# The last norm's final half-root: square root and reciprocals in place of logarithm and exponential

### What does this kernel compute?

```python
def rms_norm_2(x, gain):
    x32 = x.astype(F32)
    y = x32 * lax.rsqrt(jnp.mean(jnp.square(x32), axis=-1, keepdims=True) + EPS)
    return (y * gain.astype(F32)).astype(x.dtype)

def second_block(...):
    ...
        h = rms_norm_2(x, norm_mlp[l])
        x = x + jnp.square(jax.nn.relu(h @ w_up[l])) @ w_down[l]
    return rms_norm_2(x, norm_final)
```

### What does the change do?

For the last half (h = 0) ScalarE takes one square root of mean plus epsilon, from PSUM into `rstd`. VectorE then takes the reciprocal twice: from `rstd` into PSUM, ahead of its first scaling, and from `rstd` into `rstd` in place, between its first and its second scaling; GpSimd waits for the second. The other half keeps logarithm and exponential; its function is only rewritten without the branch on h.

```diff
-            def half_root(h, count):
+            def second_root():
 
                 after("stats_done")
-                act.activation(rstd[:, HALVES[h]], sums_at[h], ACT.Ln, scale=1.0 / D, bias=eps[:, :]) \
+                act.activation(rstd[:, HALVES[1]], sums_at[1], ACT.Ln, scale=1.0 / D, bias=eps[:, :]) \
                     .then_inc(S["half_root"], 1)
-                act.wait_ge(S["half_root"], 2 * count - 1)
-                if h == 0:
-                    act.activation(sums_at[0], rstd[:, HALVES[0]], ACT.Exp, scale=-0.5).then_inc(S["half_root"], 1)
-                act.activation(rstd[:, HALVES[h]], rstd[:, HALVES[h]], ACT.Exp, scale=-0.5).then_inc(S["half_root"], 1)
+                act.wait_ge(S["half_root"], 1)
+                act.activation(rstd[:, HALVES[1]], rstd[:, HALVES[1]], ACT.Exp, scale=-0.5).then_inc(S["half_root"], 1)
+
+            def first_root():
+
+                after("stats_done")
+                act.activation(rstd[:, HALVES[0]], sums_at[0], ACT.Sqrt, scale=1.0 / D, bias=eps[:, :]) \
+                    .then_inc(S["half_root"], 1)
...
                 if i == ITEMS + 10:
-                    half_root(1, 1)
+                    second_root()
...
             half_square(15)
-            half_root(0, 2)
+            first_root()
...
+            dve.wait_ge(S["half_root"], 3)
+            dve.reciprocal(sums_at[0], rstd[:, HALVES[0]]).then_inc(S["half_root"], 1)
             dve.wait_ge(S["half_root"], 4)
-            for k in DVE_OUT:
+            for i, k in enumerate(DVE_OUT):
+                if i == 1:
+                    dve.reciprocal(rstd[:, HALVES[0]], rstd[:, HALVES[0]]).then_inc(S["half_root"], 1)
                 last_scale(k, 0)
```

### What did one profiled run look like?

How to read it: one execution, slowest core, us unless ns; L and a number is a source line. 1 busy time by engine, 2 the same in 40 slices (tenths; PEclk the granted TensorE clock), 3 DMA queues, 4 the chain that set the end, 5 groups by cost and what they waited for, 6 DMA issues and landing times.

```text
span 2430.4 us, 31585 instructions
## 1 busy us (share of the span) xinstructions
PE 2378.7 (98%) x11548; PEld 1874.8 (77%) x11548; DVE 1620.9 (67%) x2013; ACT 1066.6 (44%) x1630; POOL 941.9 (39%) x528
## 2 busy tenths in 40 slices
PE   9999999999999999999999999999999999999997
PEld 6888648887777777777788777788877888788885
DVE  6999884467657466475766555445687777638985
ACT  5556572335544555456442333223353444444334
POOL 2899912332222222222233111222345455465554
PEclk9999999999999999999999999999999999999999
DMA  3111153221111111111032111221126666876773
GB/s 136 44 43 52 65 186 113 78 86 52 45 40 40 40 40 44 40 40 40 27 110 67 49 39 34 81 70 44 52 113 153 151 155 160 223 295 234 274 251 122
DMA packets 112228, 238.76 MB, mean 98 GB/s; under 512 B 42472, under 2 KB 45416, under 8 KB 112104
## 3 DMA queue, kind: packets, MB, share of 16 engines
q1 hardware_dynamic: 73152, 216.28, 27.3%
q10 hardware_dynamic: 38952, 20.76, 3.8%
HBM read 184.44 MB, written 46.27 MB: 95 GB/s over the span
## 4 chain that ended last, share of the span: by engine, by line
PE 81%; DVE 8%; ACT 3%; POOL 3%; issue 3%; DMA 1%; ACTq 0%; SPq 0%; DVEq 0%; POOLq 0%
PE ps_A L873 24%; PE ps_B L873 23%; PE ps_B L1378 8%; PE ps_A L1378 7%; PE ps_C L1378 4%; PE ps_D L1378 2%; POOL ta L795 1%; PE ps_C L893 1%; PE ps_B L966 1%; PE ps_B L1119 1%; PE ps_C L1011 1%; POOL accp L795 1%; PE ps_D L1104 1%; PE ps_D L1092 1%; PE ps_D L893 1%
## 5 line engine op out<-in xcount | busy, mean ns | idle before, releaser
L769 POOL CAST w_hi<-w_raw 128x1024 fp32r<-128x1024 f32 x98 | 107.9, 1101 | 1098.2 <-PE ps_A L873 476.9
L762 POOL TENSOR_TENSOR w_lo<-w_raw,w_hi 128x1024 fp32r<-128x1024 f32 x124 | 304.5, 2456 | 49.6 <-ACT w_hi L1518 41.8
L838 POOL TENSOR_TENSOR down_w_lo<-d_raw,down_w_hi 128x512 fp32r<-128x512 f32 x112 | 178.1, 1611 | 142.4 <-ACT down_w_hi L2215 142.4
L873 PE MATMUL ps_A<-HA_hi,w_hi 128*128 128x512 f32 x640 | 202.0, 397 | 3.7 <-POOL w_lo L762 2.1
L873 PE MATMUL ps_B<-HA_hi,w_hi 128*128 128x512 f32 x640 | 202.0, 397 | 1.4 <-POOL w_lo L762 1.4
L873 PE MATMUL ps_A<-HA_lo,w_hi 128*128 128x512 f32 x640 | 197.6, 390 | 0.0
L873 PE MATMUL ps_B<-HA_lo,w_hi 128*128 128x512 f32 x640 | 197.5, 390 | 0.0
L873 PE MATMUL ps_A<-HA_hi,w_lo 128*128 128x512 f32 x640 | 197.4, 390 | 0.0
L873 PE MATMUL ps_B<-HA_hi,w_lo 128*128 128x512 f32 x640 | 197.4, 390 | 0.0
L873 PEld LDWEIGHTS ps_A<-HA_hi,w_hi 128*128 128x128 f32 x640 | 117.3, 188 | 35.2 <-issue 9.9
L873 PEld LDWEIGHTS ps_A<-HA_hi,w_lo 128*128 128x128 f32 x640 | 120.2, 188 | 25.5
(11 more groups left out here) (489 smaller groups left out, 5932.6 us busy)
## 6 DMA issues: line engine op xcount, KB each, us to landing
w_raw<-w_dram SPq DMA_DIRECT2D x124, 512.0 KB, 3.2
d_raw<-w_dram SPq DMA_DIRECT2D x64, 512.0 KB, 4.4
t_raw<-u_dram SPq DMA_DIRECT2D x56, 512.0 KB, 5.8
a_raw<-w_dram SPq DMA_DIRECT2D x32, 512.0 KB, 7.6
u_dram<-b SPq DMA_DIRECT2D x56, 256.0 KB, 4.9
u_dram<-t SPq DMA_DIRECT2D x48, 256.0 KB, 7.0
X<-x_dram SPq DMA_DIRECT2D x16, 512.0 KB, 6.8
d_raw<-w_dram SPq DMA_DIRECT2D x32, 256.0 KB, 3.0
```

The costliest lines, as they stand in the source:

```text
L762: pool.tensor_tensor(w_lo[q][:, :, :], w_raw[q][:, :, :], w_hi[q][:, :, :].bitcast(F32), ALU.subtract).then_inc(S[f"w_ready{q}"], 1)
L769: pool.tensor_copy(w_hi[q][:, :, :], w_raw[q][:, :, :]).then_inc(S["w_rounded"], 1)
L838: pool.tensor_tensor(lo[:, :, :], d_raw[i % 3][:, down_parts(x), :], hi[:, :, :].bitcast(F32), ALU.subtract).then_inc(S["down_split"], 1)
L873: op = pe.matmul(AB[b][:, cols], wt[:, w0 + k, :], act[:, k, cols], start=(first and k == ks[0] and step == 0), stop=(last and k == ks[-1] ...
```

### How long did it take before?

| | before |
|---|---|
| device time, median of 3 runs | 2431.43 us (2430.79 to 2431.85) |
| profiled execution: its own time / span | 2432.2 us / 2430.4 us |
| TensorE busy | 2378.7 us (98%) |
| VectorE busy | 1620.9 us (67%) |
| ScalarE busy | 1066.6 us (44%) |
| GpSimd busy | 941.9 us (39%) |
| mean granted TensorE clock | 0.996 |

### What happened to the run time?

Change in run time: +0.17%.

| | before | changed |
|---|---|---|
| device time, median of 11 runs each | 2431.57 us | 2435.59 us (2434.89 to 2437.53) |
| ratio, 95% interval | | 1.0017, 1.0009 to 1.0025 |
| profiled execution: its own time / span | 2432.2 / 2430.4 us | 2434.89 / 2433.1 us |
| tail: start of the root's table load to the end of the span | 11.98 us | 16.61 us |

The changed kernel is 4.0 us slower, and its interval lies above 1. The timeline of the changed kernel from 2416 us to the end answers to the earlier trace rows; the idle time before an instruction is in brackets.

The account below looks back on a forecast made before the run. TensorE was taken to bound the kernel until the last column sums, then a serial tail. The first scaling 1.5 us later and the other five 3.3 us more gave +4.8 us: 2436.3 us, range 2435.0 to 2438.0.

Parts of the forecast that it names:

- The price of a long reciprocal: VectorE, last half: each 128x512 reciprocal takes 3.37 us, estimated from small ones at 6.3 ns a column.
- The other way out: VectorE's tail: a long reciprocal costs about what a scaling does (0.66 us), giving a time of about 2431 us.
- What ScalarE saves: ScalarE's tail: the second table load and the exponential before VectorE's start go, 2.0 us together.
- The first scaling, 1.5 us later: VectorE's tail: after the first reciprocal, the first scaling starts at about 2423.93, 1.5 us later than before.
- The second reciprocal, 3.3 us more for the other five scalings: VectorE, between first and second scaling: pushes the other five by 3.3 us more, ending about 2431.25 instead of 2426.45.
- The end follows VectorE: End of kernel: transfers follow VectorE's order and GpSimd is ready before it, so the end shifts by +4.8 us.
- The first table load: Start of ScalarE's tail: the load at 2418.42 is covered by the column sums, and the first pass keeps its place.
- Slower, or within 0.2%: Whole kernel: chances 0.52 slower, 0.45 within 0.2%, 0.03 faster; the shift was put at just about 0.2%.

### Why was the prediction right?

It forecast 2436.3 us, and the change measured 2435.59 us in the first 11 runs and 2437.05 us in 11 later ones (1.0017, 1.0009 to 1.0025, and 1.0020, 1.0011 to 1.0029). The cause is as it said: two reciprocals of 128x512 on VectorE, 3.36 and 3.35 us, stand on the chain of work that ends the kernel, and ScalarE gives back only 1.9 us of them. The tail, from the start of the last root's table load to the end of the span, went from 11.98 to 16.61 us.

- **The price of a long reciprocal.** In the prediction it was drawn from small ones: 166 ns for 2 columns, 254 ns for 16, so 6.3 ns a column and 3.37 us for 512. Measured: 3.361 and 3.347 us, 6.3 ns a column again. Eight more of them ahead of the first made the tail 27.10 us longer, 3.39 us each with the gap behind. The other way out, that a long reciprocal costs what a scaling does (0.66 us), is refuted by this. The Trainium skill says, in "VectorE: DVE Perf Modes", section "First, the fixed hardware budget", that the reciprocal is an iterated divide with a repeat count of 8; the page gives no time for it, and no run here shows how its repeats map to the 6.3 ns.
- **What ScalarE saves.** Forecast: 2.0 us, the second table load and the exponential, of which the sum took 1.9, with VectorE starting 0.1 us behind ScalarE's pass. Measured: VectorE's first work starts 2.09 us after the start of the root's table load, where it was 3.99 us, so 1.90 us. 1.29 us of it is the load alone: with both reciprocals left out and a second pass of ScalarE kept, the tail was 10.69 us, 1.29 us shorter than before. The Trainium skill's "ScalarE: Activation LUTs", section "Table sets: the hidden batching unit", says that Ln followed by Exp needs one load, as one set holds both; the trace of before disagrees, with a load of 1.28 us between the two, and that load is what the change saves most by.
- **The first scaling, 1.5 us later.** Measured 1.49 us.
- **The second reciprocal, 3.3 us more for the other five scalings.** Measured 3.27 us. With a copy of 0.68 us in its place the tail was 2.58 us shorter (14.03 us) and the median time 2433.56 us, so the second reciprocal isn't covered by the first tile's transfer.
- **The end follows VectorE.** VectorE ended 4.66 us later and the span's end 4.63 us later in the tail, against a forecast of 4.8 us. About 0.1 us of the difference is in the five last scalings: 3.28 us in all against 3.38 us before. GpSimd was ready 0.6 us ahead of VectorE, where 0.8 us was forecast.
- **The first table load.** The text took it as covered by the column sums. By the profile it ends last, by 0.12 us: the load at 2419.70 us, the sums, in the row below, at 2419.58 us (an end that the profile models). It is the same 0.12 us in the changed kernel, so the sum doesn't change.

```profile
2418.45 1.13 PE L1452 MATMUL ps_C<-squares,ones 128*128 128x512 f32 x2 [1.44 <-ACT squares L2229]
```

- **Slower, or within 0.2%.** The text gave 0.52 to slower by over 0.2% and 0.45 to within it, and said that a tenth of a microsecond decides. The two ratios, 1.0017 and 1.0020, lie within or on that line, and no interval settles it; all 22 runs against all 38 of before, like the tail alone, give 4.63 us, or 0.19%. So the side that the text gave a little more to didn't come out clear of the line, and which side a set of runs falls on is chance. That both medians came within 0.8 us of the forecast is in part luck too. What the forecast had no term for is the scatter ahead of the tail: the changed kernel's median differed by 1.5 us between two sets of 11 runs, while its tail agreed to 0.01 us.

### What carries over to other kernels?

Where one engine's passes follow another's to the end of the kernel, price a swap of operations by columns, not by their number: a reciprocal on VectorE at 6.3 ns a column costs five scalings of the same size, and at 512 columns it takes more than a table load of 1.28 us to pay for one. If two engines need the same result in two places, compute it once and copy it; here the copy took 0.68 us where the second reciprocal took 3.35 us, though the kernel with the copy was still 1.7 us above before (2433.56 against 2431.86 us). A change of a few microseconds at the end of a long kernel is better read from the tail of its trace than from the difference of two spans, which here said 2.7 us for a tail that had grown by 4.6 us, while all runs together said 4.6 us too.

### What did the runs show of the hardware that was not expected?

TensorE's granted clock fell from 2.4 to 1.2 GHz, for some microseconds, at the same place of the program in one execution and not in another. The changed kernel ran twice under the profiler: in one of the two traces the clock was granted at 0.50 from 1156 to 1158 us and the mean over 1149 to 1162 us was 0.87, in the other it was 1.00 throughout. In both TensorE had just waited 2.10 us for ScalarE. Eight products that took 1.13 us at the full clock took 2.08 us in the kernel before, where the grant was 0.50 from 1154 to 1156 us. Of all six traces four had this drop, and no run here shows what decides it.
